# Experts of a mixture taken in an order ranked on chip by their block counts

### What does this kernel compute?

```python
def moe_ffn(h, w_router, b_router, w_gate_up, b_gate_up, w_down, b_down):
    logits = (h @ w_router + b_router).astype(jnp.float32)
    top_v, top_e = lax.top_k(logits, TOP_K)          # TOP_K = 4 of N_EXPERTS = 32
    gate = jax.nn.softmax(top_v, axis=-1)
    ...
    def expert_block(args):
        xblk, e = args
        gu = xblk @ w_gate_up[e] + b_gate_up[e]      # 1024 x 2048
        g = jnp.minimum(gu[:, :D_FF], SWIGLU_LIMIT)
        u = jnp.clip(gu[:, D_FF:], -SWIGLU_LIMIT, SWIGLU_LIMIT)
        hid = g * jax.nn.sigmoid(SWIGLU_ALPHA * g) * (u + 1.0)
        return hid @ w_down[e] + b_down[e]           # 1024 x 1024
    ...
```

### What was edited?

Experts 0 and 1 keep places 0 and 1. The other thirty are ranked on chip by their block counts. Ranks 2 to 11, those of most blocks, go to places 3, 6, 9, ... 30, the heaviest first; ranks 12 to 31 fill the places between (2, 4, 5, 7, 8, ... 31), so that the lightest is last. Blocks are numbered in the order of the places, so the table that led from a block to the next one goes away. Ranks come from comparing keys on VectorE, and places, counts and starts by place from small matmuls. The map of biases of block 0 is made ahead of the routing.

```diff
+BLOCKS = GMAX + S // BM
+HEAVY = 10
@@
-    r_order = ["logit_parts", "logits", "rank", "counts", "starts", "etab"]
+    r_bank = {"logit_parts": 0, "logits": 1, "rank": 0, "counts": 1, "places": 0, "starts": 1, "etab": 1}
@@ sync
             z_wait(sp, "logits")
+            sp.wait_ge(ev("hot_ready"), 1)
             first_loads((21,))
             sp.wait_ge(ev("acc_set"), 1)
             first_loads((20,))
@@ gpsimd
-            (two triangles for sums over experts)
+            count_up(key_base, [[1, E]])
+            count_up(place_of_rank[:, 0:2], [[1, 2]])
+            count_up(place_of_rank[:, 2:2 + HEAVY], [[3, HEAVY]], base=3)
+            count_up(place_of_rank[:, 2 + HEAVY:E].rearrange("e (a b) -> e a b", b=2), [[3, HEAVY], [2, 2]], base=2)
...
@@ vector
+            dve.memset(onehot[3 * QR:P, :], 0.0)
+            dve.tensor_scalar(onehot[0:3 * QR, :], iota_q[0:3 * QR, 0, :], 0.0, quarter_ident[0:3 * QR, 0:1],
+                              ALU.mult, ALU.add).then_inc(ev("hot_ready"), 1)
...
+            dve.scalar_tensor_tensor(keys, nbB[0:E, :], float(GMAX), key_base, ALU.mult, ALU.add)
+            link(dve.scalar_tensor_tensor(key_col, nbT[:, 0:1], float(GMAX), key_own, ALU.mult, ALU.add))
+            link(dve.tensor_scalar(heavier, keys, key_col, None, ALU.is_gt))
+            link(dve.tensor_reduce(rank_col, heavier, AX.X, ALU.add))
+            link(dve.scalar_tensor_tensor(by_rank, places, rank_col, place_of_rank, ALU.is_equal, ALU.mult))
+            link(dve.tensor_reduce(place_col, by_rank, AX.X, ALU.add))
+            dve.tensor_scalar(own_place, ident[0:E, 0:E], place_col, None, ALU.mult)
+            dve.tensor_scalar(at_place[:, 0:E], places, place_col, None, ALU.is_equal)
+            dve.tensor_scalar(at_place[:, E:2 * E], places, place_col, None, ALU.is_gt).then_inc(ev("place_ready"), 1)
...
+            bank = z_wait(dve, "places")
+            dve.tensor_scalar(ahead.rearrange("j (r e) -> j r e", r=NQT), bank[0:E, 0:E].unsqueeze(1).to_broadcast([E, NQT, E]),
+                              place_col, None, ALU.is_gt).then_inc(ev("ahead_ready"), 1)
...
-            last_is_least()
-            places_of_blocks()
+            dve.tensor_copy(table[0:1, ORDER_AT:ORDER_AT + E], order)
+            dve.tensor_copy(table[0:1, NB_AT + 1:NB_AT + E], nb[:, rest])
+            dve.tensor_copy(table[0:1, START_AT + 1:START_AT + E], st[:, rest])
...
             def block_after(g):
-                at_next = dve.value_load(table[0:1, bass.ds(g + (BLOCK_AT + 1), 1)], min_val=0, max_val=GMAX - 1)
-                return at_next, dve.value_load(table[0:1, bass.ds(at_next, 1)], min_val=0, max_val=E - 1)
+                return g + 1, dve.value_load(table[0:1, bass.ds(g + 1, 1)], min_val=0, max_val=E - 1)
@@ tensor
+            pe.wait_ge(ev("place_ready"), 1)
+            bank = z_open("places")
+            pe.matmul(bank[0:E, 0:E], ones[0:E, 0:E], own_place, start=True, stop=True, skip_group_check=True)
+            pe.matmul(bank[0:E, E:2 * E], e_col, at_place[:, 0:E], start=True, stop=True, skip_group_check=True)
+            last = pe.matmul(bank[0:E, 2 * E:4 * E], nbT[:, 0:E], at_place, start=True, stop=True, skip_group_check=True)
+            z_put(last, "places")
...
```

More of the change, by code:

```diff
@@ L47 @@
 BIG = 12582912.0
-EVENTS = ("acc_done", "acc_set", "ada_added", "ada_made", "angle_ready", "bias_part_ready", "bias_rest_ready",
+EVENTS = ("acc_done", "acc_set", "ada_added", "ahead_ready", "ada_made", "angle_ready", "bias_part_ready", "bias_rest_ready",
           "c_act_ready", "cmp_ready", "comb_done", "consts", "counters", "mul2_ready", "x2_half", "counts_ready", "crep_ready",
@@ L54 @@
           "mask_ready", "merged_ready", "mod_col_ready", "mod_zeroed", "modT_done", "mT_parts", "negm_ready", "negtop_ready",
-          "next_ready", "now_ready", "order_ready", "out0_ready", "out1_ready", "p_norm", "part_out", "pool_steps", "prod_ready",
+          "next_ready", "now_ready", "order_ready", "out0_ready", "out1_ready", "p_norm", "part_out", "place_ready", "pool_steps", "prod_ready",
           "rope_ready", "rows_made", "rstd_ready", "scaled", "s_done", "sel_ready", "selg_ready", "sig_done", "sig_ready",
@@ L217, in bass_hybrid_layer @@
         iota_q = cut(P).rearrange("p (q j) -> p q j", q=NG)
-        slot_base = cut(GMAX)
-        block_hot = cut(GMAX)
+        slot_base = cut(BLOCKS)
+        block_hot = cut(BLOCKS)
         slots_gates = cut(4 * E).rearrange("p (e n) -> p e n", n=4)
@@ L232, in bass_hybrid_layer @@
         at[0] = router_at
-        iota_g = cut(GMAX)
-        tri_inc = cut(P)[0:E, :]
-        tri_exc = cut(P)[0:E, :]
+        iota_g = cut(BLOCKS)
+        ident_of_e = cut(P)[0:E, :]
+        e_col, key_base, place_of_rank = (cut(E)[0:E, :] for _ in range(3))
         lg, lrep, mask, ex, dtmp = (by_tile(cut(TILES * E)) for _ in range(5))
@@ L240, in bass_hybrid_layer @@
         nbB, stB, enB = cut(E), cut(E), cut(E)
+        keys, heavier, by_rank, placed, own_place = (cut(E)[0:E, :] for _ in range(5))
+        at_place = cut(2 * E)[0:E, :]
+        ahead = cut(P)[0:E, :]
+        key_col, key_own, rank_col, place_col = (cut(1)[0:E, :] for _ in range(4))
         nbT = cut(P)[0:E, :]
-        block_e, cmp = cut(GMAX), cut(GMAX)
-        key, least, moved, lasts = cut(E), cut(E), cut(E), cut(4 * E).rearrange("p (r e) -> p r e", r=4)
-        steps_at, one, few = cut(2 * GMAX).rearrange("p (r g) -> p r g", r=2), cut(1), cut(8)
         logit_parts = cut(S)
@@ L247, in bass_hybrid_layer @@
         assert at[0] <= 4 * D - FF // 2
-        table = sb("table", [1, 2 * GMAX + 5 * E + 8], I32)
-        ORDER_AT, BLOCK_AT = GMAX + 4 * E + 1, GMAX + 5 * E + 1
-        GU_AT, DOWN_AT, TOTAL_AT = GMAX + 2 * E, GMAX + 3 * E, GMAX + 4 * E
+        table = sb("table", [1, BLOCKS + 5 * E + 1], I32)
+        NB_AT, START_AT, GU_AT, DOWN_AT, ORDER_AT, TOTAL_AT = (BLOCKS + i * E for i in range(6))
         sm = sb("sm", [P, 48])
@@ L326, in z_use @@
         def z_use(name):
-            if name in r_order:
-                k = r_order.index(name)
-                return NZ + k % 2, k // 2 + 1
+            if name in r_bank:
+                k = list(r_bank).index(name)
+                return NZ + r_bank[name], [r_bank[n] for n in list(r_bank)[:k + 1]].count(r_bank[name])
             k = z_order.index(name)
@@ L434, in load_b_ada @@
                               b_ada_rows[q:q + 1, j0:j1, :].to_broadcast([QR, j1 - j0, P])).then_inc(sem, 16)
+        ROUTE_CONSTS = 9
         @block.sync
@@ L601, in _ @@
             pool.wait_ge(ev("h2_ready"), 2 * TILES)
[L602 to L615, removed]
+            def count_up(dst, pattern, base=0, down_rows=0):
+                pool.iota(dst, pattern=pattern, base=base, channel_multiplier=down_rows,
+                          allow_small_or_imprecise_dtypes=True).then_inc(ev("counters"), 1)
@@ new lines, in _ @@
+            count_up(iota_q, [[0, NG], [1, BM]])
+            count_up(key_base, [[1, E]])
+            count_up(iota_g, [[1, BLOCKS]])
+            count_up(place_of_rank[:, 0:2], [[1, 2]])
+            count_up(place_of_rank[:, 2:2 + HEAVY], [[3, HEAVY]], base=3)
+            count_up(place_of_rank[:, 2 + HEAVY:E].rearrange("e (a b) -> e a b", b=2), [[3, HEAVY], [2, 2]], base=2)
+            count_up(e_col, [[0, E]], down_rows=1)
+            count_up(slot_base, [[BM, BLOCKS]])
+            pool.memset(ident_of_e, 0.0).then_inc(ev("pool_steps"), 1)
@@ L618, in _ @@
+            pool.wait_ge(ev("counters"), 2)
+            for e in range(2):
+                pool.memset(key_base[:, e:e + 1], 1.0e5 * (2 - e)).then_inc(ev("pool_steps"), 1)
+            pool.wait_ge(ev("pool_steps"), 7 + HALF)
+            pool.affine_select(out=ident_of_e, in_=ident_of_e, compare_op=ALU.not_equal, fill=1.0, base=0,
+                               pattern=[[0, NQT], [-1, E]], channel_multiplier=1).then_inc(ev("counters"), 1)
         @block.scalar
@@ L802, in _ @@
             act.activation(gT, bank[:, 0:TILES * P], ACT.Copy).then_inc(ev("gT_ready"), 1)
-            act.wait_ge(ev("table_ready"), 1)
+            act.wait_ge(ev("order_ready"), 1)
             total = act.value_load(table[0:1, TOTAL_AT:TOTAL_AT + 1], min_val=1, max_val=GMAX - 1)
@@ L1210, in _ @@
             dve.wait_ge(ev("h2_ready"), 2 * TILES)
+            dve.memset(onehot[3 * QR:P, :], 0.0)
+            dve.wait_ge(ev("counters"), 1)
+            dve.tensor_scalar(onehot[0:3 * QR, :], iota_q[0:3 * QR, 0, :], 0.0, quarter_ident[0:3 * QR, 0:1],
+                              ALU.mult, ALU.add).then_inc(ev("hot_ready"), 1)
+            dve.wait_ge(ev("counters"), ROUTE_CONSTS)
+            link(dve.tensor_tensor(keys, key_base, ident[0:E, 0:E], ALU.mult))
+            link(dve.tensor_reduce(key_own, keys, AX.X, ALU.add))
             bank = z_wait(dve, "logits")
@@ L1243, in _ @@
             link(dve.tensor_scalar(slot_next, slot_next, -1.0, None, ALU.add))
-            dve.wait_ge(ev("counters"), 5)
```

(74 more changed lines are left out.)

### What does the profiler show before the change?

One profiled execution on the slowest core, in us unless ns is written; L12 is line 12 of the kernel. 1 busy time (PEld: TensorE's weight loads), 2 busy tenths in 40 slices (PEclk: granted clock), 3 DMA queues, 4 the chain that ended last, 5 costly groups with the idle time before them and its releaser, 6 DMA issues.

```text
span 1253.7 us, 26574 instructions
## 1 busy us (share of the span) xinstructions
PE 1001.9 (80%) x9961; PEld 480.5 (38%) x9962; DVE 472.1 (38%) x1162; ACT 165.3 (13%) x286; POOL 12.3 (1%) x39
## 2 busy tenths in 40 slices
PE   4899999988976776668878999998566699668775
PEld 1667777763332231212423343343121134322322
DVE  1885887885231121112323332333121133212223
ACT  2221223051110100001001111101000010101011
POOL 1100000000000000000000000000000000000000
PEclk9899999998997887778989999999887799988899
DMA  9987875799999999999999999569999999999996
GB/s 343 378 290 248 292 248 190 232 410 423 425 425 426 425 426 424 425 426 425 406 371 427 424 367 426 218 253 425 424 425 427 427 425 414 424 426 425 426 424 272
DMA packets 73050, 474.38 MB, mean 378 GB/s; under 512 B 7528, under 2 KB 9512, under 8 KB 39052
## 3 DMA queue, kind: packets, MB, share of 16 engines
q1 hardware_dynamic: 69904, 469.39, 91.6%
q10 hardware_dynamic: 2588, 3.03, 0.9%
q0 software_dynamic: 480, 0.83, 0.3%
HBM read 472.17 MB, written 1.06 MB: 377 GB/s over the span
## 4 chain that ended last, share of the span: by engine, by line
PE 45%; DMA 24%; SPq 15%; DVE 8%; issue 5%; ACT 1%; DVEq 1%; ACTq 0%
PE bank L1843 18%; PE acc L1476 11%; DMA gate_up<-in_w_gate_up_dram 11%; SPq L403 9%; PE bank L1874 9%; DMA down<-in_w_gate_up_dram 8%; SPq L415 4%; DMA gate_up<-in_w_ada_dram 3%; DMA gate_up<-in_w_down_dram 3%; PE acc L1791 2%; DVE front L1378 1%; DVE mod L1384 1%; PE bank L1498 1%; DVE mod L1406 1%; DVE front L1394 1%
## 5 line engine op out<-in xcount | busy, mean ns | idle before, releaser
L1843 PE MATMUL bank<-gate_up,mod 128*32 128x512 f32 x2128 | 295.7, 684 | 125.0 <-DMA gate_up<-in_w_gate_up_dram 95.2
L1843 PEld LDWEIGHTS bank<-gate_up,mod 128*32 128x32 f32 x2128 | 68.2, 118 | 294.4 <-issue 158.6
L1377 DVE TENSOR_SCALAR front<-bank 128x256 f32<-128x256 f32 x50 | 21.2, 425 | 396.0 <-PE bank L1843 396.0
L1874 PE MATMUL bank<-gate_up,front 128*32 128x256 f32 x2272 | 133.7, 381 | 25.0 <-DVE front L1394 14.1
L1476 PE MATMUL acc<-gate_up_r 128*128 128x512 f32 (+1 forms) x544 | 134.0, 392 | 4.6 <-DVE gate_up_r L837 3.1
L809 ACT ACTIVATE front<-front 128x256 f32<-128x256 f32 x50 | 20.8, 416 | 848.6 <-DVE front L1377 848.6
L1843 PE MATMUL bank<-down,mod 128*32 128x512 f32 x768 | 99.8, 645 | 28.8 <-DMA down<-in_w_gate_up_dram 22.3
L1476 PEld LDWEIGHTS acc<-gate_up_r 128*128 128x128 f32 x544 | 99.5, 190 | 30.8 <-issue 5.7
L1874 PEld LDWEIGHTS bank<-gate_up,front 128*32 128x32 f32 x2272 | 69.9, 110 | 84.1 <-issue 19.5
L1340 DVE TENSOR_SCALAR front<-front 128x2 f32 (+1 forms) x101 | 23.1, 229 | 190.4 <-issue 190.3
L372 DVE TENSOR_TENSOR gate_up_r<-gate_up,gate_up_r 128x4096 fp32r<-128x4096 f32 (+1 forms) x18 | 73.2, 4069 | 0.6
(11 more groups left out here) (318 smaller groups left out, 725.7 us busy)
## 6 DMA issues: line engine op xcount, KB each, us to landing
gate_up<-in_w_gate_up_dram SPq DMA_DIRECT2D x87, 2048.0 KB, 38.7
gate_up<-in_w_down_dram SPq DMA_DIRECT2D x96, 1024.0 KB, 32.4
down<-in_w_gate_up_dram SPq DMA_DIRECT2D x21, 2048.0 KB, 33.7
gate_up<-in_w_ada_dram SPq DMA_DIRECT2D x12, 2048.0 KB, 13.4
x_room<-in_w_gate_up_dram SPq DMA_DIRECT2D x12, 2048.0 KB, 37.6
down<-in_w_down_dram SPq DMA_DIRECT2D x22, 1024.0 KB, 35.1
gate_up<-in_w_in_dram SPq DMA_DIRECT2D x9, 2048.0 KB, 9.1
gate_up<-in_w_gate_up_dram SPq DMA_DIRECT2D x12, 1024.0 KB, 10.0
```

The source lines that it names most:

```text
L1377: dve.tensor_scalar(g_cap, banks[4][:, 0:HW], LIMIT, None, ALU.min).then_inc(ev("g_ready"), 1)
L1843: last = pe.matmul(banks[4][q * BM:(q + 1) * BM, :], xT[:, k * BM:(k + 1) * BM], w.rearrange("p a (i q n) -> p q a i n", q=NG, n=2 * BM)[: ...
L1874: last = pe.matmul(banks[7][q * BM:(q + 1) * BM, 0:HW], hidT[:, k * BM:(k + 1) * BM], in_groups(w[:, k % 2, :])[:, q], start=(k == 0), sto ...
```

### What were the times without the change?

| | us |
|---|---|
| median of 3 runs | 1258.57 |
| lowest and highest | 1257.5, 1258.91 |
| the profiled execution, its time | 1255.43 |
| its span | 1253.7 |
| TensorE busy in the span | 1001.9 |
| VectorE busy in the span | 472.1 |
| PE waited for DMA gate_up<-in_w_gate_up_dram at L1843 | 95.2 |
| HBM read | 472.17 MB |

### What was expected?

The weight stream was taken to bound the expert stage; its 38.4 us of loss would shrink to about 17 us, returning 21 us, with routing counted as nothing: 1237.5 us, range 1231 to 1244.

### What happened to the run time?

The kernel now needs 1.5% less time.

| | before | after |
|---|---|---|
| median of 4 runs, us | 1258.63 | 1238.22 |
| lowest and highest, us | 1257.5, 1258.91 | 1237.86, 1238.56 |
| span of the profiled execution, us | 1253.7 | 1236.1 |
| TensorE busy in the span, us | 1001.9 | 993.1 |
| PE waited for DMA gate_up<-in_w_gate_up_dram at the gate-up line, us | 95.2 | 79.0 |

The ratio is 0.9845, with a 95% interval from 0.9829 to 0.9861: the kernel is 20.4 us faster by the medians. The two profiled executions differ by 17.6 us only, as the one of before happened to be 3 us quicker than that kernel's median.

A forecast was written before the change was run, and what follows sets the result against it.

The forecast's parts named there:

- The stream is the bound: Expert stage from 296 us on: weight stream bounds, 29.6 us an expert at 425 GB/s; six slices lose 38.4 us together.
- The heavy experts lose where they stand close: Expert stage, old order: nearly all of the 38.4 us lost falls where 4, 1, 2, 2, 3, 1, 5 blocks follow each other.
- Two light experts give back 2 x 14.7 us of lag: Expert stage, new order: the two light experts between experts of several blocks give back 2 x 14.7 us.
- What is left is 15.1 us for the five-block expert and 0.8 us for each four-block one: Stream loss remaining in the new order: 15.1 us at place 3, about 0.8 us per four-block expert, the rest nothing.
- The sum of 17 us: Expert stage, new order: total stream loss still expected from the five-block and four-block experts, about 17 us.
- Two-block experts cost nothing: Expert stage, new order: experts other than the five-block and four-block ones were to cost the stream nothing.
- The routing arithmetic moves TensorE's start by less than 1 us and counts nothing: Routing before the expert stage: TensorE's start stays within 1 us of 296.41 us; the stream has work queued, so nothing counted.
- The way to slower: Heaviest three experts, early and close: light ones at lower clock give back some 3 us, time 1275 us; slower had chance 0.04.
- the 21 us forecast: Expert stage: gain from the new order, 38.4 us of stream loss before less 17 us remaining, 21 us.

### Why was the prediction right, and what it left out?

The time forecast was 1237.5 us, the measured one 1238.2 us. The main cause is shown: the weight stream is the bound of the expert stage, and it stands still when TensorE, behind with a heavy expert (one of three blocks or more), frees none of the 22 slots of weights: at the five-block expert SyncE, which issues the loads, waited 31.3 us for it to be done with one piece. The change put two light experts (of one block) behind each of the four heavy ones and so shortened the time of standing still from 38.4 to 15.9 us. When the new code was made to take the experts in the old order, it took 1258.1 us beside 1257.1 us of the kernel before.

- *The stream is the bound, and what it loses can be summed from the slices of the page.* Right. Over seven other kernels (the one before and six variants of the changed one) the time followed the summed stops to within 3.0 us, while the stops went from 14.3 us less than the change's to 29.8 us more.
- *The heavy experts lose where they stand close, as 4, 1, 2, 2, 3, 1, 5 blocks.* Right: the five-block expert's own stop was 27.9 us there and 15.3 us in the new order. The gap has to be wide enough: with one light expert between two heavy ones in place of two, the kernel took 1264.7 us, slower than the kernel before (ratio 1.0060).
- *Two light experts give back 2 x 14.7 us of lag (the time by which TensorE is behind the stream).* Right. TensorE was waiting for weights again at 468.7 us, in the first block behind the two light experts that follow the five-block one.
- *What is left is 15.1 us for the five-block expert and 0.8 us for each four-block one.* Right but for small sizes. The first was 15.3 us, between 371 and 433 us. With its fifth block left out the kernel took 1223.1 us, 12.3 us less than the change. The four-block experts cost nothing and 0.7 us here, and one of them up to 2.2 us in other orders. The sum of 17 us was 1 us too high.
- *Two-block experts cost nothing.* Right. Six of them in a row left the time where it was (ratio 0.9846 against 0.9845). So of the ten experts that the change spreads, six needn't have been.
- *The routing arithmetic moves TensorE's start by less than 1 us and counts nothing.* It began 1.39 us later, at 297.80 us, of which 1.24 us was there before the changed code. But in six variants of the changed kernel it began at 297.95 to 302.15 us, while the last operation ahead of that code moved by less than 1 us, so the routing's own share is between 0.15 and 5.1 us by these traces, one of each. The term was within its bound in the changed kernel, but not as safely as it was put: at 302.15 us the stream fell to 408 GB/s in that slice and lost 1.8 us. Why it varies stays open.
- *The way to slower: light experts at the lower clock would give back only 3 us.* That didn't happen: from 400 to 600 us the granted clock was 1.00, with TensorE busy for 37.9 us of the first 40 and 142.5 us of the other 160.

The hit to within 1 us is partly luck. The stops shrank by 22.5 us, more than the 21 us forecast, and the time by only 20.4 us by the medians (19.5 us by the ratio); what lies between is outside the stage's stops and was in no term.

What the prediction left out is TensorE's own standstill between places 10 and 11 (the first place is 0), at the turn of a loop that holds eleven experts: 7.40 us in the kernel before, right behind a four-block expert, where the stream then lost 4.0 us (between 627 and 658 us); 10.50 us in the kernel after, where a light expert stands between the four-block one and the turn and another behind it. The stream ran at 424 GB/s round it, so it cost nothing. With the five-block expert in place of the three-block one at place 12, the kernel took 1247.1 us, 11.2 us more than the change; there the two light experts ahead of it took 41.0 us with the standstill in place of 29.5, and TensorE was still behind when the five-block expert began. The added lag fits that loss, though no run took the standstill away. The forecast held because the order happened to leave room there.

### What carries over to other kernels?

Where a ring of buffers is filled by a stream that is the bound, ask of each heavy item how long it holds its buffers against the work that is queued, and of the light items behind it how much lag each gives back; both can be read from one heavy and one light item in the trace. Order the items so that the lag is gone before the next heavy one, and count the engine's own standstills as lag. A single item that is too heavy for the ring costs about the same wherever the lag is gone before it (15.3 us with the five-block expert at place 3, 17.2 us at place 18), so past that point order has little left to give; where lag is left, it costs more (24.2 us at place 12).

### What did the runs show of the hardware?

TensorE stood still for 7.4 to 11.4 us at the turn of its long loop, waiting for nothing that the profile shows, in all eight traces. This is the chain of waits by time of the kernel after, round the standstill:

```profile
612.43 6.05 PE bank L1844 x56
621.52 3.66 PE bank L1875 x64
625.18 10.50 issue
635.69 1.93 PE bank L1844 x8
```

The loop is taken again only there: its body has eleven of the 32 places and runs twice, and the last ten stand behind it. At the other places of this trace, place 22 behind the loop among them, no such wait reached 1 us. It was 7.4 us in the kernel before, and the order isn't what made it longer: the new code with the experts in the old order stood still for 10.57 us. The Trainium skill (Runtime: NRT & Kernel Launch, Instruction fetch mechanics) says that a taken branch whose target isn't in the sequencer's current window makes it fetch that page by DMA before it can go on. The place fits, the end of the loop's body, but no run here shows that this is the cause, or why it takes so long.

After the standstill the first eight gate-up matmuls took 1.93 us, where the same eight took 1.07 us at the start of place 6 (462.06 us). These rows (by stretch: us, busy us and count of each engine, granted clock, DMA share, GB/s) give the granted clock of both, 0.50 after the standstill and 1.00 at place 6:

```profile
460.00:464.00 4.00, 3.33 (x52) 1.36 (x48) 0.42 (x1) 0.00 (x0) 0.00 (x0) 1.00 1.00 418
635.69:637.62 1.93, 1.93 (x14) 0.55 (x18) 0.00 (x0) 0.00 (x0) 0.00 (x0) 0.50 1.00 424
```

The Trainium skill (TensorE: Matmul & The Clock Gate, Part 1) gives 1.2 GHz for an idle array and 2.4 GHz for a busy one, and the rows agree, with half the clock and 1.8 times the time.
